# Attention, all slots: ScalarE's first exponential goes ahead of its copy of the attention output

## The edit

In ScalarE's program, in every slot, the exponential of the first head of slot s is issued ahead of the copy of the output of slot s-2 out of its PSUM bank; before, it was issued behind it. The copies of turned outputs, the copy of the turned probabilities and the second exponential keep their places.

```diff
@@ -3253,10 +3253,10 @@
                                 take_v(x)
                     if 3 <= s < SLOTS + 3 and tile_of(s - 3)[1] == SAMPLE:
                         take_turned_out(s - 3)
+                    if s < SLOTS:
+                        exponential(s, 0)
                     if 2 <= s < SLOTS + 2:
                         take_out(s - 2)
-                    if s < SLOTS:
-                        exponential(s, 0)
                     if 1 <= s < SLOTS + 1:
                         take_probs(s - 1, 0)
                     if s < SLOTS:
```

## The computation

```python
def _attend(q, k, v, bias, valid):
    s = jnp.einsum('bqhd,bkhd->bhqk', q, k, preferred_element_type=jnp.float32)
    s = s * (ATT_DH ** -0.5) + bias[None]
    if valid is not None:
        s = jnp.where(valid, s, NEG_INF)
    p = jax.nn.softmax(s, axis=-1)
    return jnp.einsum('bhqk,bkhd->bqhd', p.astype(v.dtype), v)
```

## The kernel as it stood

| | |
|---|---|
| time, median of 3 runs | 2844.79 us (2843.39 to 2846.07) |
| the profiled execution: its time, its span | 2843.96 us, 2842.2 us |
| TensorE busy (PE) | 2765.8 us, 97% of the span |
| VectorE (DVE), ScalarE (ACT), GpSimd (POOL) busy | 1328.3, 1018.4, 1021.6 us |
| the attention's slots, 1412 to 1940 us: PE, DVE, ACT busy | 512.81, 217.18, 237.25 of 528 us |
| granted TensorE clock in that stretch | 1.00 |

### One profiled run, no edit

One profiled execution on the slowest core, in us unless ns is written; L12 is line 12 of the kernel. 1 busy time (PEld: TensorE's weight loads), 2 busy tenths in 40 slices (PEclk: granted clock), 3 DMA queues, 4 the chain that ended last, 5 costly groups with the idle time before them and its releaser, 6 DMA issues. The chain is left out here.

```text
span 2842.2 us, 49174 instructions
## 1 busy us (share of the span) xinstructions
PE 2765.8 (97%) x19659; PEld 2608.9 (92%) x19659; DVE 1328.3 (47%) x2407; ACT 1018.4 (36%) x1967; POOL 1021.6 (36%) x676
## 2 busy tenths in 40 slices
PE   7999998999999999999999999998999999999998
PEld 6988887999999999999988888878999999999997
DVE  6433344785556553112344444444875555652113
ACT  6444444433232233112244444444432223322123
POOL 2211213744444446243402121104644444446420
PEclk9999999999999999999999999999999999999999
DMA  6221315432222226120423344336422222235211
GB/s 194 99 90 42 93 49 187 148 110 74 70 71 74 76 91 222 60 92 22 147 86 116 115 127 121 99 108 221 136 85 81 76 72 71 70 116 203 95 53 67
DMA packets 341586, 293.46 MB, mean 103 GB/s; under 512 B 24096, under 2 KB 306736, under 8 KB 340464
## 3 DMA queue, kind: packets, MB, share of 16 engines
q1 hardware_dynamic: 340544, 289.92, 32.2%
q10 hardware_dynamic: 816, 0.39, 0.0%
HBM read 221.26 MB, written 91.01 MB: 110 GB/s over the span
## 5 line engine op out<-in xcount | busy, mean ns | idle before, releaser
L99 PE MATMUL f_ps<-f_x_hi,f_w_hi 128*128 128x288 f32 (+2 forms) x2880 | 893.6, 310 | 10.1 <-POOL f_x_lo L993 5.9
L100 PE MATMUL f_ps<-f_x_hi,f_w_lo 128*128 128x288 f32 (+2 forms) x2880 | 891.2, 309 | 0.0
L101 PE MATMUL f_ps<-f_x_lo,f_w_hi 128*128 128x288 f32 (+2 forms) x2880 | 889.4, 309 | 0.0
L99 PEld LDWEIGHTS f_ps<-f_x_hi,f_w_hi 128*128 128x128 f32 x2880 | 541.3, 188 | 13.9 <-POOL f_x_lo L993 6.4
L101 PEld LDWEIGHTS f_ps<-f_x_lo,f_w_hi 128*128 128x128 f32 x2880 | 543.1, 189 | 1.9
L100 PEld LDWEIGHTS f_ps<-f_x_hi,f_w_lo 128*128 128x128 f32 x2880 | 541.9, 188 | 1.9
L982 POOL TENSOR_TENSOR f_w_lo<-f_w_whole,f_w_hi 128x512 fp32r<-128x512 f32 x136 | 190.9, 1412 | 390.8 <-DVE f_w_whole L1517 171.9
L1694 DVE TENSOR_TENSOR res<-res,f_ps 128x384 f32<-128x384 f32 (+1 forms) x184 | 104.1, 566 | 410.7 <-PE f_ps L101 401.4
L1540 DVE TENSOR_TENSOR res<-f_ps,res 128x288 f32<-128x288 f32 x308 | 140.3, 458 | 208.3 <-PE f_ps L101 199.1
L1540 DVE TENSOR_TENSOR f<-f_ps,f 128x288 f32<-128x288 f32 x308 | 139.9, 457 | 159.0 <-PE f_ps L101 149.3
L99 PE MATMUL f_ps<-f_x_hi 128*128 128x288 f32 (+1 forms) x566 | 175.9, 311 | 11.7 <-DVE f_x_lo L1583 11.7
(11 more groups left out here) (355 smaller groups left out, 5728.8 us busy)
## 6 DMA issues: line engine op xcount, KB each, us to landing
first_operands<-hid_rows SPq DMA_DIRECT2D x44, 576.0 KB, 5.3
f_raw<-in_ffn_w_down SPq DMA_DIRECT2D x48, 384.0 KB, 3.5
hid_rows<-f SPq DMA_DIRECT2D x44, 288.0 KB, 2.1
hid_rows<-res SPq DMA_DIRECT2D x44, 288.0 KB, 2.1
mix_w_stage<-in_gla_w_in SPq DMA_DIRECT2D x24, 512.0 KB, 3.9
f_raw<-in_ffn_w_gate SPq DMA_DIRECT2D x22, 512.0 KB, 4.1
f_raw<-in_ffn_w_up SPq DMA_DIRECT2D x22, 512.0 KB, 5.4
res<-in_ffn_w_gate SPq DMA_DIRECT2D x22, 512.0 KB, 4.1
```

The costliest lines, as they stand in the source:

```text
L99: pe.matmul(out, w_hi, x_hi, start=first, stop=False)
L100: pe.matmul(out, w_lo, x_hi, start=False, stop=False)
L101: return pe.matmul(out, w_hi, x_lo, start=False, stop=last)
```

## On the chip

Slower: a run takes 0.57% more time than it did.

| | before | after |
|---|---|---|
| time, median | 2844.09 us (2840.72 to 2846.07) | 2859.78 us (2859.59 to 2860.67) |
| ratio | | 1.0057, 95% interval 1.0044 to 1.0069 |
| profiled span | 2842.2 us | 2858.2 us |
| TensorE busy (PE) | 2765.8 us | 2764.2 us |

What follows compares the result with a forecast made beforehand. The prediction took TensorE to bound the attention. A loss of 21 us, less 3 to 4 us for earlier probabilities and perhaps 1 for slack, made about 16 us slower: 2861 us, range 2852 to 2867.

Steps and rivals of the forecast that it cites:

- TensorE bounds the stretch: In the attention, TensorE is busy for 512.81 of 528 us and runs in order, so waits delay everything behind them.
- The copy comes later by bias end plus exponential: ScalarE's output copy, slots j = 4 to 8: 0.47 to 0.9 us later, 0.1 for j = 8; 21 us for eight pairs.
- Narrower turns meet the bank only behind a projection piece: Slots whose turn has one part: TensorE meets the bank after a projection piece, which hides the delay; no cost.
- The copy of the turned probabilities comes about 0.4 us earlier: Slots without a projection: TensorE waits for this copy, so some five gain 0.4 us; 3 to 4 us given back.
- short projection pieces perhaps 1 more: TensorE behind short projection pieces: some slack there may give back 1 us more.
- The terms for j = 4 to 8: Delays in two-part slots: 0.9, 0.7, 0.47, 0.47 and 0.1 us; 2.6 us per pair, 21 us for eight.
- The strongest way to the other side: TensorE's slack hides the later copy in all slots; only earlier probabilities count: about 2842 us; no separate chance given.

## Afterwards

### Why the prediction was right

The change made the kernel slower by 15.7 us, and the main cause is the late copy of the attention's output out of its PSUM bank. ScalarE copies it only behind an exponential of 0.83 us. Probabilities wider than 384 columns are turned in two parts, and TensorE needs that very bank for part 1 of the first head's turn: its idle gap ahead of part 1 grew from 0.19 us to 1.06, 0.84, 0.62 and 0.62 us in the slots j = 4 to 7 of every pair, 19 us in all. Two runs show that this is the cause and does not merely go along with it: with TensorE's need for the bank moved behind three steps of projection matmuls, the new order and the old one took 2836.0 and 2836.9 us; and with ScalarE only waiting for VectorE ahead of the copy, and the exponential behind it, the kernel took 2845.2 us against 2844.3. The prediction said this mechanism, 2861 us against 2859.8 measured. Point by point:

- *TensorE bounds the stretch, and a wait that it meets delays everything behind it.* Held: the slots j = 4, 6 and 7 grew by what the gap in front of part 1 grew, 0.43 us where it went from 0.19 to 0.62. The Trainium skill states the order that this rests on in "PSUM — Partial Sum Buffer", section "Engine vs sequencer instructions": ScalarE's queue is strict first in, first out, and matmuls start and end in program order. The trace agrees: in the third pair's first slot the exponential at the head of ScalarE's program waited 3.28 us for VectorE, the copy waited behind it, and TensorE then waited 1.59 us for the copy.
- *The copy comes later by bias end plus exponential, minus the time at which the output is ready: 0.9 us for j = 4, 0.7 for 5, 0.47 for 6 and 7, 0.1 for 8.* The gap ahead of part 1 grew by 0.87, 0.65, 0.43, 0.43 and 0.04 us, alike in all eight pairs. All are a little smaller: 19.4 us (2.42 times 8) where 21 was forecast.
- *Narrower turns meet the bank only behind a projection piece, which hides the delay.* Held in all slots but one: with the new order only in j = 0 to 3 and 8 the kernel took 2844.6 us, the same as before. (Two slots j = 2 have no projection; there TensorE did wait 0.70 us for the copy, but a later wait of theirs shrank, and they grew by only 0.08 us each.) The Trainium skill, in "Perfetto Trace Analysis", section "Optimizing Tensor Performance", advises letting independent matmul groups rotate through the PSUM banks, so that the copy out of one overlaps the matmuls of the next. The trace agrees, and shows the measure: the copy is hidden behind 1.5 us of projection matmuls, and not behind a part 0 whose weight loads take 0.31 us.
- *The copy of the turned probabilities comes about 0.4 us earlier; five slots without a projection give 3 to 4 us back for it, and short projection pieces perhaps 1 more.* Held: in the five slots without a projection and with two parts (one in the second pair, four in the last) the gap ahead of the second head's turn shrank from between 0.99 and 1.26 us to about 0.4, 3.8 us in all. Behind the short pieces, of 256 columns instead of 384, a gap of about 0.1 us (once 0.2) went, 1.1 us in all; that is why j = 5 grew by 0.54 us and not by 0.65.
- *What was left out:* the slot in which GpSimd masks the bias late. There the copy waits behind a wait of the exponential, and the slot grew by 1.97 us. The terms for j = 4 to 8, 1.6 us too high in sum, and this omission nearly cancel, so that the forecast came so close is in part luck.

The strongest way to the other side, that slack hides the later copy in all slots and about 2842 us result, did not happen; moving part 1 of the turn behind the projection shows what it takes to make it happen.

### What to carry to other kernels

Before an instruction is put ahead of a copy out of PSUM, look up what the copy releases, and how much work the in-order consumer has between the fill of that bank and the next need of it. ScalarE is busy for 36% of this kernel's span and still sets the pace through such a release, and the delay is paid again in each slot whose consumer meets the bank too early. Here the cure lay on the consumer's side: putting other matmuls between the fill and the reuse of the bank brought the kernel to 7 to 8 us under the time before, with either order on ScalarE.

### What the runs showed beside

A copy that has its input can still be held by a wait that belongs to the instruction ahead of it: one late mask on GpSimd, two engines away, cost TensorE 1.59 us through ScalarE's order.

In the profiled execution of the run with the new order outside j = 4 to 7, TensorE's granted clock fell for one short stretch in the last pair. Busy time of each engine in three stretches, then the granted clock (1.00 is full speed, 2.4 GHz):

```profile
1905.00:1913.00 8.00, 6.56 (x52) 4.90 (x50) 3.99 (x11) 3.32 (x8) 0.58 (x2) 0.98 0.56 162
1913.00:1916.50 3.50, 3.50 (x22) 2.00 (x22) 1.30 (x3) 0.58 (x1) 0.00 (x0) 0.55 0.00 0
1916.50:1924.00 7.50, 6.06 (x61) 4.16 (x57) 4.39 (x13) 3.75 (x10) 0.00 (x0) 1.00 0.75 271
```

A mean of 0.55 over 3.5 us is most of that time at the lower level of 1.2 GHz. The engine had been busy for 6.56 of the 8 us before; most of them, from 1907.05 on, lie in a slot without a projection, and so does the stretch itself. The slot in which the clock fell (j = 6) took 1.37 us longer than in the trace of before; in the traces of before and after it is not drawn out (6.20 and 5.82 us). So this was seen in one execution alone, and it explains nothing of the result; why the clock fell there is open.
